# Moving ScalarE's eviction of transposed probabilities behind the softmax exponential of the same slot

**Profile.** How to read it: one execution, slowest core, us unless ns; L and a number is a source line. 1 busy time by engine, 2 the same in 40 slices (tenths; PEclk the granted TensorE clock), 3 DMA queues, 4 the chain that set the end, 5 groups by cost and what they waited for, 6 DMA issues and landing times.

```text
span 1880.5 us, 23448 instructions
## 1 busy us (share of the span) xinstructions
PE 1725.3 (92%) x8509; PEld 1313.3 (70%) x8509; DVE 1004.2 (53%) x1617; ACT 724.5 (39%) x1251; POOL 366.8 (20%) x315
## 2 busy tenths in 40 slices
PE   1999999889999899999999988999956999999997
PEld 1555465567777676877867766888855888888885
DVE  5554422435545554455544455775454566667485
ACT  0321110344453534434445354341121445455373
POOL 3221150000010101102011021000002252527355
PEclk9999999899999999999999998999957999999998
DMA  9343241122221111111111011653352787889694
GB/s 336 138 170 128 91 96 24 56 68 68 68 66 54 51 35 51 52 34 51 51 35 51 23 51 56 239 207 137 122 209 47 245 283 258 276 272 339 215 371 137
DMA packets 146649, 247.13 MB, mean 131 GB/s; under 512 B 6248, under 2 KB 69808, under 8 KB 145232
## 3 DMA queue, kind: packets, MB, share of 16 engines
q1 hardware_dynamic: 138560, 217.82, 34.1%
q0 software_dynamic: 7984, 27.93, 6.1%
HBM read 210.60 MB, written 36.18 MB: 131 GB/s over the span
## 4 chain that ended last, share of the span: by engine, by line
PE 84%; DVE 8%; issue 3%; DMA 3%; ACT 2%; SPq 0%; POOL 0%; DVEq 0%; ACTq 0%; POOLq 0%
PE psum L1709 10%; PE psum L1808 9%; PE psum L1869 8%; PE psum L2023 5%; PE psum L2024 4%; PE psum L2028 4%; PE psum L1837 4%; PE psum L1729 3%; PE psum L1898 3%; PE psum L1901 2%; PE psum L1892 2%; PE psum L1886 2%; PE psum L2066 2%; PE psum L1887 2%; PE psum L1895 2%
## 5 line engine op out<-in xcount | busy, mean ns | idle before, releaser
L755 POOL TENSOR_SCALAR arena<-arena 128x128 f32<-128x128 f32 (+7 forms) x32 | 77.4, 2418 | 732.5 <-ACT arena L982 732.5
L1356 DVE TENSOR_REDUCE negm<-psum 128x1 f32<-128x640 f32 (+7 forms) x128 | 90.5, 707 | 234.5 <-PE psum L1810 230.6
L1869 PE MATMUL psum<-kv,arena 128*128 128x64 f32 x1464 | 191.5, 274 | 23.2 <-DVE arena L1303 11.8
L1869 PEld LDWEIGHTS psum<-kv,arena 128*128 128x128 f32 x1464 | 183.2, 196 | 29.7 <-DVE arena L395 13.9
L1709 PE MATMUL psum<-arena 128*128 128x512 f32 (+2 forms) x512 | 188.6, 521 | 0.0
L2023 PE MATMUL psum<-heads_r,kv_r 128*128 128x512 f32 x384 | 150.8, 393 | 15.2 <-DVE kv_r L1595 15.2
L1589 DVE TENSOR_TENSOR arena_r<-arena,heads_r 128x2048 fp32r<-128x2048 f32 x64 | 146.7, 2353 | 15.0 <-ACT heads_r L1052 15.0
L1808 PE MATMUL psum<-kv,heads 112*128 112x512 f32 (+7 forms) x384 | 146.2, 486 | 8.4 <-ACT arena L982 5.5
L2024 PE MATMUL psum<-heads_r,kv_r 128*128 128x512 f32 x384 | 150.6, 392 | 0.0
L1709 PEld LDWEIGHTS psum<-arena 128*128 128x128 f32 x512 | 95.8, 192 | 76.5 <-issue 73.6
L1837 PE MATMUL psum<-ident,arena 128*128 128x128 f32 x828 | 130.9, 281 | 17.8 <-ACT arena L961 15.7
(11 more groups left out here) (400 smaller groups left out, 3361.2 us busy)
## 6 DMA issues: line engine op xcount, KB each, us to landing
arena<-in_w_exp_gate_dram SPq DMA_DIRECT2D x16, 2048.0 KB, 12.0
arena<-in_w_exp_down_dram SPq DMA_DIRECT2D x16, 2048.0 KB, 12.5
arena<-in_w_exp_up_dram SPq DMA_DIRECT2D x16, 2048.0 KB, 13.7
arena<-in_w_in_dram SPq DMA_DIRECT2D x48, 512.0 KB, 4.1
arena<-in_w_ada_dram SPq DMA_DIRECT2D x7, 2048.0 KB, 15.4
z_dram<-arena SPq DMA_DIRECT2D x48, 256.0 KB, 2.3
arena<-z_dram SPq DMA_DIRECT2D x8, 1536.0 KB, 7.4
bc<-in_w_ada_dram SPq DMA_DIRECT2D x4, 2048.0 KB, 8.0
```

The costliest lines, as they stand in the source:

```text
L1356: dve.tensor_reduce(m1, score_buf(u)[:, 0:w], AX.X, ALU.max, negate=True).then_inc(max_ok, 1)
L1869: mm = pe.matmul(psum[:, bank, c * HD:(c + 1) * HD], pt[:, j * P:(j + 1) * P], v, start=(j == 0), stop=(j == u["nb"] - 1))
```

**Timings so far.**

| | us |
|---|---|
| median of 3 runs | 1882.15 |
| lowest, highest | 1879.01, 1882.28 |
| the profiled execution | 1882.28 |
| its span in the trace | 1880.5 |

**Reference program.**

```python
# NSA: 8 heads; window of 512 keys ("win"), chosen blocks of keys ("slc"), 63 compressed keys ("cmp")
s = jnp.einsum('bqghd,bkgd->bghqk', qb, kw) * scale
p = masked_softmax(s - alibi * dist, mask)
o_win = jnp.einsum('bghqk,bkgd->bqghd', p, vw)
...
return gb[..., 0:1] * o_cmp + gb[..., 1:2] * o_slc + gb[..., 2:3] * o_win
...
# stick-breaking attention: 4 heads ("sb"), over all earlier keys
a = jnp.where(mask, jnp.exp(z + r), 0.0)
...
# sliding window of 128 with sinks: 4 heads ("swa")
...
y = g[:, :, 0] * (o_a @ w_branch_a) + g[:, :, 1] * (o_b @ w_branch_b) + g[:, :, 2] * (o_c @ w_branch_c)
```

**Change tried.** ScalarE's copies of the even transposed groups of a slot move from ahead of that slot's softmax exponential to behind it. All instructions and waits stay the same; only ScalarE's order within a slot differs. VectorE already copies its groups behind its row maximum.

```diff
             for q, s in enumerate(slots):
                 u = s["unit"]
-                for t in s["T"]:
-                    evacuate_groups(act, t, 0)
                 if u:
                     k, w = u["kind"], width(u)
                     act.wait_ge(max_ok, q + 1)
...
                                        bias=negm[:, q % 4:q % 4 + 1])
                     act.activation(prob[q % 2][:, 0:w], src, ACT.Exp, bias=negm[:, q % 4:q % 4 + 1],
                                    accum_out=den[:, u["n"] % 2, col:col + 1]).then_inc(p_ok, 1)
+                for t in s["T"]:
+                    evacuate_groups(act, t, 0)
                 if "cmp" in s:
                     act.wait_ge(cmp_in, s["n"] + 1)
                     act.activation(cmp_p, cmp_s, ACT.Exp).then_inc(cmp_e, 1)
```

**Outcome.** Run time went up by 1.2%.

The kernel after took 1899.38 us (median of 4 timed runs, 1895.67 to 1913.62), the kernel before 1881.55 us beside it: a ratio of 1.0118, 95% interval 1.0072 to 1.0166. (This ratio, like those in the table of the experiments, is the recorded estimate over the runs and not the quotient of the two medians, which is 1.0095.) The kernel is slower by about 18 us, beyond the range of 1878 to 1892 us. The profiled execution took 1903.99 us, with a span of 1902.2 us.

What follows compares the result with a forecast made beforehand. The prediction took TensorE to bound the attention. It set 9 us of later copies against 5 us of shorter waits on the exponential, near 4 us in all, for 1886 us, between 1878 and 1892.

Steps and rivals of the forecast that it cites:

- 9 us of cost: Copies made later in slots 4 and 5, slot 3, between two groups and in tiles 0 to 3: 9 us lost.
- 5 us given back: Shorter TensorE waits on ScalarE's exponential, in late slots of tile 7, rides and the long wait: an estimated 5 us.
- slots 4 and 5: The values product needs the same slot's copies at once; 0.6 or about 0.9 us later, 6 us over tiles 4 to 7.
- slot 3 and the copies between two groups: Smaller cost of later copies in slot 3 and between two groups: 1 to 2 us.
- the 0.9 us: In slots 4 and 5, the copy's delay where ScalarE has the four-block group: about 0.9 us.
- The waits of 0.95 and 1.39 us late in tile 7: Late slots of tile 7: scores wait 0.95 us for an exponential behind a ride's copy; that wait goes.
- the long one of 5.6 us: TensorE's single longest wait ending on ScalarE's exponential, 5.6 us: perhaps 1 us of it given back.

**Why the prediction was wrong.**

The prediction had the direction right, slower, and it named two of the three slots that lose; it forecast 4 us, and 18 were measured. Its sum was 9 us of cost less 5 us given back. The traces show 15.1 us of added waits in slots 3 to 5 and about 2.5 us fewer elsewhere; at full clock the change cost 14.8 us, and the lower clock about 6 us more.

Each of the eight tiles of queries has 20 slots, with one head's softmax in each. Of the transposed groups ScalarE copies those with an even number, VectorE the others.

- **Main cause.** ScalarE's copies came to stand behind VectorE's row maximum and ScalarE's own exponential, and in slots 3, 4 and 5 of each tile of queries TensorE's next product, or its next transposition, needs those copies in the same slot. With the new order in those three slots alone the kernel took 1906.27 us, 1.0114 of before; with the new order everywhere but there, 1880.54 us, 0.9982 of before. Taken at full clock (span times granted clock), the first cost 15.4 us and the second gained 0.4 us, against 14.8 us lost by the whole change. In the traces TensorE's waits in the three slots grew from 8.1 to 23.2 us.
- **The failed step: slot 3.** The prediction named slots 4 and 5 as those in which the values product needs the copies of the same slot, and put slot 3 and the copies between two groups at 1 to 2 us without a row. Slot 3's waits grew by 9.3 us, from 1.1 to 10.3. Two things were missing. First, the product of slot 3 needs the copies of its slot too: only one transposition, of the compressed probabilities (0.61 us), stands between. Second, the prediction counted a copy as late by the exponential and its own length only, as if the maximum were always on time. In slot 3 it is not: VectorE is still at slot 2's work, of which the sums of the compressed probabilities alone take about 1.7 us (429.65 to 431.33 in tile 1), and a copy behind the maximum inherits that. In tile 1 the copy had run 1.8 us before the maximum began; after the change it ran 0.9 us behind the maximum's start, and TensorE idled 2.58 us.
- **What the runs with slot 3 alone show.** With only slot 3 changed the kernel took 1903.30 us; with VectorE's sums also moved behind the maximum, 1888.16 us, and that move alone left the time at 1.0001 of before. So the late maximum accounts for about half of what slot 3 loses at full clock (8.9 us became 4.6). Of the rest, 3.2 us are waits of 0.8 us in each of tiles 4 to 7, where TensorE transposes the next group only once ScalarE has copied the first. Those are mostly the exponential: with the copies behind the maximum but ahead of the exponential in every slot they were 0.3 us or less. In tile 3 the wait of 1.66 us has ScalarE's wait for gate weights ahead of it, and a wait of 1.05 us was there before the change.
- **Slots 4 and 5: the mechanism right, the size near.** The prediction expected 0.6 us in each of them where ScalarE copies a group of one 128x128 block, 0.9 us where it copies one of four, and 6 us for tiles 4 to 7. Slot 5 went from 0.96 to 1.54 us in each of tiles 4 to 7 and slot 4 from nothing to 0.65 us: 4.9 us. ScalarE had the one-block group in all eight of these slots (a copy of 0.27 us), so the 0.9 us applied to none of them. The added waits are the length of the exponential: with the copies held behind the maximum but ahead of the exponential, slots 4 and 5 waited no longer than before.
- **What it gives back: too high.** The prediction took 5 us off for waits on the exponential. Outside slots 3 to 5 TensorE's waits of all kinds shrank by about 2.5 us in the trace; with the new order in those other slots alone the time at full clock fell by 0.4 us, which is within the scatter. The waits of 0.95 and 1.39 us late in tile 7 went, as foreseen. But the four waits of 1.35 us where TensorE needs the exponential within the slot became 1.28 to 1.34 us, as VectorE's maximum had set them and not the copy; the long one of 5.6 us did not move; and a new wait of 0.89 us for a copy came in tile 7.
- **The clock: not in the sum.** In the mean of its executions the low clock cost 82.9 us in the kernel after and 77.0 us in the one before, a further 6 us, uncertain by about 3 us, as the executions of the kernel after scatter by 8.7 us in it (standard deviation). The windows tie a fall of the clock to single waits: with slot 3 alone changed, the granted clock was 0.66, 0.66 and 0.83 in windows of 10 us around and behind its waits of 2.57, 2.50 and 1.55 us, and 1.00 at the same slots before. With VectorE's sums moved, the first two waits were 0.86 and 0.77 us, and the granted clock was 1.00 in all three windows. The Trainium skill, "TensorE: Matmul & The Clock Gate", section "What's actually happening", has a hardware block set the clock by how busy the array has lately been; the trace agrees as far as the idle time comes first. It does not fall at each such wait: in the kernel after it was still 1.00 in the 10 us around the wait of 2.58 us. Whether the kernel with slot 3 alone changed truly loses more to the clock than those with all three slots changed, 88.1 us against 82.9 and 85.2, is not shown: the gaps are about as large as the scatter of the means.
- **The order of the queue.** The Trainium skill, "PSUM — Partial Sum Buffer", section "Engine vs sequencer instructions", says that ScalarE's queue is strict first in, first out. The trace agrees: at the wait of 2.58 us the group had lain transposed in PSUM since 429.30 us, while ScalarE stood idle for 2.10 us in front of the exponential.

**What to carry to other kernels.**

An instruction that is moved behind a wait inherits all that stands ahead of what it waits for: here the other engine's queue, not only the 0.4 to 0.8 us of the maximum. Price such a move slot by slot, and first in the slots whose consumer comes at once, or with one short instruction between; the average slot, where the copy had time to spare, says nothing of the loss. An engine that is idle 60% of the span, as ScalarE is, uses that idle time for copies ahead of its long wait; ask of a reordering for latency whether the instruction moved forward was held by what it jumps over, or by something else.

**What the runs showed of the hardware.**

TensorE's idle time cost more than itself here, as the clock fell with it. With the copies late in slot 3 only, waits that grew by 9.1 us in the trace came with 11.1 us more at the low clock on the mean of six executions, and six matmuls right behind an idle time of 2.50 us took 1.55 us, where they took 0.88 us in the kernel after. The price is not fixed: with the copies late in slots 3, 4 and 5, waits that grew by 15.3 us came with 8.2 us more at the low clock.

Executions of one and the same kernel differ mostly by this clock: the nine of the kernel after had a granted clock of 0.949 to 0.961 and spans of 1912.7 to 1893.9 us, while span times clock stayed within 1815 to 1821 us.
